# Spreading the samples' rows of q over the partitions by transfers from SBUF instead of by GpSimd

**Profile.** One profiled execution on the slowest core, in us unless ns is written; L12 is line 12 of the kernel. 1 busy time (PEld: TensorE's weight loads), 2 busy tenths in 40 slices (PEclk: granted clock), 3 DMA queues, 4 the chain that ended last, 5 costly groups with the idle time before them and its releaser, 6 DMA issues.

```text
span 1246.6 us, 14295 instructions
## 1 busy us (share of the span) xinstructions
PE 1154.3 (93%) x5512; PEld 562.5 (45%) x5512; DVE 335.5 (27%) x814; ACT 181.5 (15%) x353; POOL 45.6 (4%) x87
## 2 busy tenths in 40 slices
PE   8999999699999999999989898989898989899896
PEld 6887888378343343334333333333232323333332
DVE  3795523615212122121212121211202021212113
ACT  3114213213010101101010101011010101010102
POOL 4000001100000000000000000000000000000000
PEclk9999999798899999999999999999999999999999
DMA  9389333894799999999999999999999999999993
GB/s 299 100 279 295 126 115 132 325 424 155 303 428 427 427 429 428 427 426 428 429 428 427 427 427 428 429 429 427 426 427 428 428 426 427 428 428 428 428 428 152
DMA packets 65576, 457.43 MB, mean 367 GB/s; under 512 B 5491, under 2 KB 34379, under 8 KB 40837
## 3 DMA queue, kind: packets, MB, share of 16 engines
q1 hardware_dynamic: 62576, 452.00, 88.3%
q10 hardware_dynamic: 1117, 3.04, 0.6%
q0 software_dynamic: 1856, 2.02, 0.6%
HBM read 453.71 MB, written 3.81 MB: 367 GB/s over the span
## 4 chain that ended last, share of the span: by engine, by line
DMA 48%; PE 45%; DVE 4%; ACT 1%; issue 1%; ACTq 0%; SPq 0%; POOL 0%; DVEq 0%
DMA ring<-in_w_e 47%; PE ps L1595 17%; PE ps L1313 11%; PE ps L1614 5%; PE ps L1332 3%; DVE ring L1004 2%; PE ps L1571 1%; PE ps L1562 1%; PE ps L1516 1%; PE ps L1475 1%; PE ps L1260 1%; PE ps L1249 1%; PE ps L1507 1%; PE ps L1604 0%; PE ps L1254 0%
## 5 line engine op out<-in xcount | busy, mean ns | idle before, releaser
L1595 PE MATMUL ps<-ring,mixed 128*64 128x512 f32 x1536 | 346.8, 596 | 39.6 <-DMA ring<-in_w_e 38.4
L1614 PE MATMUL ps<-ring,mixed 128*64 128x512 f32 x1024 | 228.3, 598 | 0.7 <-issue 0.7
L1595 PEld LDWEIGHTS ps<-ring,mixed 128*64 128x64 f32 x1536 | 105.1, 137 | 265.6 <-issue 182.0
L1154 DVE TENSOR_SCALAR mixed<-ps 128x512 f32<-128x512 f32 x32 | 22.1, 692 | 590.6 <-PE ps L1595 590.6
L1614 PEld LDWEIGHTS ps<-ring,mixed 128*64 128x64 f32 x1024 | 71.5, 137 | 155.5 <-issue 143.3
L728 ACT ACTIVATE mixed<-mixed 128x512 f32<-128x512 f32 x32 | 20.2, 630 | 521.6 <-DVE mixed L1154 521.6
L1571 PEld LDWEIGHTS ps<-mixed 128*128 128x128 f32 x512 | 64.1, 200 | 25.8 <-issue 24.3
L1571 PE MATMUL ps<-mixed 128*128 128x128 f32 x512 | 70.0, 291 | 1.3 <-ACT rstd L710 1.3
L738 ACT ACTIVATE mixed<-ps 64x512 f32<-64x512 f32 x64 | 37.8, 591 | 227.8 <-PE ps L1614 227.4
L1595 PE MATMUL ps<-mixed 128*64 128x512 f32 x256 | 58.2, 596 | 9.4 <-DMA mixed<-in_w_e 9.4
L1141 DVE SCALAR_TENSOR_TENSOR mixed<-mixed,gates 128x1024 f32<-128x1024 f32 x15 | 19.3, 1284 | 153.1 <-ACT mixed L738 153.1
(11 more groups left out here) (299 smaller groups left out, 796.1 us busy)
## 6 DMA issues: line engine op xcount, KB each, us to landing
ring<-in_w_e SPq DMA_DIRECT2D x160, 2048.0 KB, 23.3
low<-in_w_e SPq DMA_DIRECT2D x15, 2048.0 KB, 27.5
mixed<-in_w_e SPq DMA_DIRECT2D x15, 2048.0 KB, 31.9
ring<-in_w_in SPq DMA_DIRECT2D x8, 1024.0 KB, 15.6
ring<-in_cache_mem_k SPq DMA_DIRECT2D x8, 1024.0 KB, 4.8
ring<-in_cache_mem_v SPq DMA_DIRECT2D x8, 1024.0 KB, 8.5
ring<-in_w_k SPq DMA_DIRECT2D x4, 1024.0 KB, 8.9
ring<-in_w_v SPq DMA_DIRECT2D x4, 1024.0 KB, 12.6
```

Of the source, the lines that this page charges most:

```text
L1154: dve.tensor_scalar(g1, ps[0][:, :], LIMIT, None, ALU.min).then_inc(S["g_clamped"], 1)
L1595: m = pe.matmul(ps[gu][CAP * i:CAP * i + CAP, :], xeT[:, k, CAP * e2:CAP * e2 + CAP], w[:, D * gu + 512 * i:D * gu + 512 * i + 512], start ...
L1614: m = pe.matmul(ps[3][CAP * i:CAP * i + CAP, :], hTv[:, k % 4, CAP * (k // 4):CAP * (k // 4) + CAP], ring[:, s, D * (k % 2) + 512 * i:D * ...
```

**Timings so far.**

- time, median of 3: 1248.11 us (1247.31 to 1250.53)
- profiled execution: its own time, its span: 1248.22 us, 1246.6 us
- PE busy: 1154.3 us (93%)
- VectorE (DVE) busy: 335.5 us (27%)
- GpSimd (POOL) busy: 45.6 us (4%)
- chain that ended last: DMA 48%, PE 45%, DVE 4%
- traffic: 457.43 MB, mean 367 GB/s

**Reference program.**

```python
def cross_attention(xn, k, v, w_q, w_o):
    B, T, _ = xn.shape
    q = (xn @ w_q).reshape(B, T, XA_HEADS, XA_HEAD_DIM)           # samples: B = 8, T = 1, 4 heads of 256
    s = jnp.einsum('bthd,bmhd->bhtm', q, k.astype(q.dtype)).astype(jnp.float32) * (XA_HEAD_DIM ** -0.5)
    p = jax.nn.softmax(s, axis=-1).astype(v.dtype)
    o = jnp.einsum('bhtm,bmhd->bthd', p, v).reshape(B, T, D_MODEL).astype(xn.dtype)
    return o @ w_o
...
    x = x + y
    x = x + cross_attention(rms_norm(x, g_xa), mem_k, mem_v, xa_w[0], xa_w[1])
    x = x + routed_experts(rms_norm(x, g_moe), moe_w)
```

**Change tried.** The rows of q are spread by transfers that read one row of `qs` 128 times and write one row to each partition. There are six buffers, in `xn`, `sq` and `qrow`, the last no longer used for the moved rows. SyncE's queue issues six of the transfers after the second block of cached values, and the last two just ahead of the fifth and the sixth block. Each has a semaphore and a count of its own to wait for, since semaphores of earlier stages are used again. GpSimd has no part in it; it clears `lg` after the last dots.

```diff
-        qb = xnf[:, 0:2 * D].rearrange("p (i c) -> p i c", i=2)
+        qb = [xnf[:, 0:D], xnf[:, D:2 * D], sqf[:, 0:D], sqf[:, D:2 * D], qrow[:, 0:D], qrow[:, D:2 * D]]
+
+        QB_LANDED = [("qrow_loaded", 16), ("qb_ready", 16), ("h0_loaded", 32), ("gain_loaded", 32), ("mem_loaded", 32),
+                     ("xb_loaded", 32), ("qrow_loaded", 32), ("qb_ready", 32)]
...
+            def spread(b):
+
+                sp.dma_start(qb[b % len(qb)], qs[b:b + 1, :].unsqueeze(1).to_broadcast([1, P, D])).then_inc(S[QB_LANDED[b][0]], 16)
+
             for kind, count in FRONT:
                 for i in range(count):
                     n = START[kind] + i
...
+                    if kind == "vc" and i in (4, 5):
+                        spread(i + 2)
                     dst = slot(n).rearrange("p (t c) -> p t c", t=2) if kind in ("kc", "vc") else wslot(n)
                     sp.dma_start(dst, source(kind, i)).then_inc(filled[n % RING], 16)
+                    if kind == "vc" and i == 1:
+                        sp.wait_ge(S["qs_kept"], 2)
+                        for b in range(len(qb)):
+                            spread(b)
...
-            pool.wait_ge(S["qrow_loaded"], 32)
-            pool.wait_ge(S["pick_ready"], 2)
-            pool.wait_ge(S["consts"], CONSTS)
-            for b in range(NB):
-                if b >= 2:
-                    pool.wait_ge(S["kc_freed"], b - 1)
-                r = 32 * (b % 4)
-                pool.partition_broadcast(qb[:, b % 2, :], qrow[r:r + 1, D * (b // 4):D * (b // 4) + D], P).then_inc(S["qb_ready"], 1)
-
-            pool.wait_ge(S["sum_done"], 2)
+            pool.wait_ge(S["kc_freed"], NB)
             pool.memset(lg, 0.0).then_inc(S["lg_zeroed"], 1)
...
-            act.wait_ge(S["qs_kept"], 2)
-            for g in range(2):
-                act.dma_start(qrow[0:97:32, D * g:D * g + D], qs[4 * g:4 * g + 4, :]).then_inc(S["qrow_loaded"], 16)
-
...
-                dve.wait_ge(S["qb_ready"], b + 1)
+                dve.wait_ge(S[QB_LANDED[b][0]], QB_LANDED[b][1])
...
-                        q = qb[:, b % 2, HD * h:HD * h + HD]
+                        q = qb[b % len(qb)][:, HD * h:HD * h + HD]
```

**Forecast.** VectorE's dot products were taken to bound the kernel where the change acts. Savings of 6.4 us from GpSimd's spreadings, 0.3 and 0.5 us of PE clock, about 7 us, gave 1241 us, range 1236 to 1262.

**Effect.** The kernel now needs 10.3% more time.

The kernel with the change took 1376.39 us (median of 4 runs, 1374.21 to 1378.21) beside 1247.71 us for the kernel before (1246.75 to 1250.53): a ratio of 1.1027, 95% interval 1.1014 to 1.1040. It is 129 us slower.

The account below looks back on a forecast made before the run.

Parts of the forecast that it names:

- One transfer was put at 3.7 us: Before the first dots, one 512 KB transfer (2.54 us plus 1.2 us for bytes) replaces a hop and a GpSimd spreading.
- the strongest way to slower: In the spreading transfers, all 16 engines read one row at one engine's pace: 20 us each, about 1375 us; chance 0.25.
- The port: For the transfers' source rows, the skill gives rows 0 to 3 one port of about 27 GB/s together.
- VectorE loses about 0.93 us to each spreading by GpSimd: In the samples' dots, VectorE is held seven times besides the first sample's; removing this saves some 6.4 us.
- The last two transfers fit in front of their dots: In the DMA queue, the last two transfers queue between key and value loads and land before their dots; no size given.
- What the dots save comes off the end nearly one for one: From the softmax on, PE runs nearly without a gap, so dots ending near 232 instead of 238.4 shorten the kernel.
- PE gets back 0.5 us of clock: After the shorter idle time ahead of the softmax, PE regains about 0.5 us of clock.

**Why the prediction was wrong.**

The main cause of the 129 us is the source of the transfers: 16 DMA engines read one row of SBUF and get about 27 GB/s together. In the kernel with the change, the first four samples' dots started 19.0 to 19.3 us apart, each as its row of q landed, the eighth sample's 157.9 us after the first transfer was issued, and PE stood 105.9 us instead of 11.0 ahead of the samples' softmax, because VectorE's dots wait for q. One such transfer alone took 20.88 us; the same bytes to the same 128 partitions from 128 rows took 2.96 us, and from one row of HBM 3.46 us. In the kernel, other source rows alone brought the time from 1376.39 to 1250.36 us, and the same rows of q read from HBM to 1250.89 us.

- **One transfer was put at 3.7 us, 2.54 us and 1.2 us for its bytes: this is the step that failed.** The 1.2 us were worked out with the rate of all 16 engines, which held for loads that come from HBM and go to all partitions. With one source row that term is about 19 us, and eight such transfers, one behind the other, account for the loss. With a source row for each partition the estimate was good: the first transfer took 3.9 us, and the first dots started at 208.95 to 209.50 us, against 209.26 before.
- **The right mechanism was named as the strongest way to slower, with 1375 us, and given a chance of 0.25.** One row of SBUF does give all 16 engines little, and the 20 us for each of eight were near the 19.4 us from one sample to the next. That the time came within 1.4 us is in part luck, since 0.6 us eight times is 4.8 us. The figure of 20 us was luck too: it was worked out from the pace of one engine (4 KB in 0.16 us), while the runs show a limit that neighbouring rows share. What was wrong was the weight, and the range of 1236 to 1262 us that left it out. Against it stood four packets of 4 KB, from four neighbouring rows, that took 0.16 us each in the trace before. That was a poor witness, since a transfer of 16 KB says nothing about a lasting rate. At 512 KB, four neighbouring rows took 22.67 us, and a packet of theirs 0.60 us on the mean instead of 0.16.
- **The port.** The Trainium skill, "SBUF — State Buffer", section "Door 1: The DMA port swizzle", groups the partitions into 16 ports, rows 0 to 3 on one, and states 27.6 GB/s for them. The measurements, in which these rows were read, agree: rows 0 to 3 took 22.67 us for 512 KB, rows 0, 8, 16 and 24, on four ports by the Trainium skill, 6.70 us, and rows 0 to 15, also on four, 6.89 us. Rows 0, 8, ... 120, on eight, took about 4 us.
- **VectorE loses about 0.93 us to each spreading by GpSimd, 6.4 us in all: right.** Without GpSimd a sample's dots took 2.85 us where they had come every 3.7. With fast source rows and no late transfer, the dots ended early enough for PE to go on 5.8 us sooner.
- **The last two transfers fit in front of their dots between the key and value loads: wrong, and hidden behind the main cause.** With fast source rows and those two in the place that the change gives them, VectorE waited 4.10 and 2.42 us for them and the kernel took 1250.36 us, 0.22% more than before. Issued ahead of the third value block, the kernel took 1243.39 us, 0.38% less than before. The place in the queue alone was worth 7.0 us by the medians and 4.5 us between the profiled executions. Both kernels read other rows than those of q, so this time is not that of a kernel that computes the layer.
- **What the dots save comes off the end nearly one for one, and PE gets back 0.5 us of clock: half right.** Lateness came through whole, 127.8 us at the softmax and 127.6 in the span. Of 5.8 us of earliness, 3.6 were left at the experts' first multiplications. The rest went through PE's granted clock: the projection after the attention took 31.78 us at 0.90, instead of 30.18 at 0.95 in the profiled kernel before, and the 32 multiplications ahead of the experts' first 6.23 us instead of 5.42. But a second execution of the kernel before took 31.71 us for the projection too, and 17.65 us instead of 20.06 from the softmax to the projection. The forecast 0.5 us of clock is smaller than what the clock changes between two executions of one kernel, and whether it was gained is not shown.

Two things stay open. One is why the four packets in the trace before took only 0.16 us each. The other is the size of the loss that is left with fast source rows: 2.7 us by the medians, 1.3 us between the profiled executions, whose softmax began 1.4 us apart. Of its ten executions the four with the lowest mean clock (0.980) took 1251.28 to 1252.22 us, the others (0.982 to 0.984) 1247.75 to 1250.60 us; the kernel before had 0.983 to 0.987.

**What to carry to other kernels.**

Ask of each transfer which rows it reads and which it writes, not only how many bytes it has: 512 KB took 20.9 us from one row of SBUF and 3.0 us from 128. To spread one row over the partitions by DMA, read it from HBM (3.5 us, after a hop of 32 KB), and issue the transfer ahead of large loads that aren't yet needed. The two were measured apart: the row from HBM, with the last two transfers late in the queue, took 1250.89 us, which is no gain over GpSimd's 1247.61, and the early place gained only with rows that are not those of q. The kernel with both was not run. Where a rival mechanism costs 100 us and the forecast gain is 7, a few small packets are no ground to leave it out of the range.

**What the runs showed of the hardware that was not expected.**

- DMA engines that wait for one port count as busy: 97% busy at 28 GB/s. Share and GB/s must be read together; apart, they would say that the kernel was bound by traffic.
- A slow transfer also holds the queue that issued it. The issues of the third and fourth transfer took 32.87 us, against 2.15 us where each partition read its own row, and every value block behind them was issued late.
- Four neighbouring rows of SBUF gave no more than one (22.67 and 20.88 us for 512 KB), and four rows eight apart gave the same bytes in 6.70 us.
- Two executions of the same kernel had PE's clock low in different stages: the projection took 30.18 us at 0.95 in one and 31.71 at 0.91 in the other, the stretch ahead of it 20.06 and 17.65 us.
